# Gate and up weights of the expert loop given back and requested in halves

## What was changed

Each of the gate and up transfers is split by chunks into two of 0.5 MB: chunks 0 to 3 and chunks 4 to 7. A new count `s_gh_ps` is raised when the first four chunks of a step have been multiplied; the first halves are requested on it, the second halves on `s_gu_ps` as before. ACT requests the first up half at the head of `follow`, ahead of the copy of the turned hidden rows, and the second half where the whole stood. PE waits for all eight transfers before a step's first product. The semaphore `s_rtab_set` is dropped, and its one use counts on `s_lt_done`.

```diff
+        c_halves = (slice(0, KC // 2), slice(KC // 2, KC))
...
             def load_gate_up(a, k, e):
-                sp.dma_start(wgu[a][:, k, 0, :, :], w_gate[ds(e), :, :].rearrange("a (p c) f -> p (a c) f", c=KC)).then_inc(gu_in[a], 16)
-                sp.dma_start(wgu[a][:, k, 1, :, :], w_up[ds(e), :, :].rearrange("a (p c) f -> p (a c) f", c=KC)).then_inc(gu_in[a], 16)
+                for c in c_halves:
+                    sp.dma_start(wgu[a][:, k, 0, c, :], w_gate[ds(e), :, :].rearrange("a (p c) f -> p (a c) f", c=KC)[:, c, :]).then_inc(gu_in[a], 16)
+                    sp.dma_start(wgu[a][:, k, 1, c, :], w_up[ds(e), :, :].rearrange("a (p c) f -> p (a c) f", c=KC)[:, c, :]).then_inc(gu_in[a], 16)
...
             def gate_up_weights(it, a):
-                sp.wait_ge(s_gu_ps, 1 + it * 2 + a)
-                for k in range(2):
-                    sp.dma_start(wgu[a][:, k, 0, :, :], w_gate[ds(it * 4 + (2 * a + k)), :, :].rearrange("a (p c) f -> p (a c) f", c=KC)).then_inc(gu_in[a], 16)
+                for part, freed in zip(c_halves, (s_gh_ps, s_gu_ps)):
+                    sp.wait_ge(freed, 1 + it * 2 + a)
+                    for k in range(2):
+                        sp.dma_start(wgu[a][:, k, 0, part, :], w_gate[ds(it * 4 + (2 * a + k)), :, :].rearrange("a (p c) f -> p (a c) f", c=KC)[:, part, :]).then_inc(gu_in[a], 16)
...
+            pool.sem_inc(s_gh_ps, 2)
...
-            def up_weights(it, a):
+            def up_weights(it, a, second):
                 j = it * 2 + a
-                act.wait_ge(s_gu_ps, 1 + j)
+                part = c_halves[second]
+                act.wait_ge((s_gh_ps, s_gu_ps)[second], 1 + j)
                 for k in range(2):
-                    act.dma_start(wgu[a][:, k, 1, :, :], w_up[ds(it * 4 + (2 * a + k)), :, :].rearrange("a (p c) f -> p (a c) f", c=KC)).then_inc(gu_in[a], 16)
+                    act.dma_start(wgu[a][:, k, 1, part, :], w_up[ds(it * 4 + (2 * a + k)), :, :].rearrange("a (p c) f -> p (a c) f", c=KC)[:, part, :]).then_inc(gu_in[a], 16)
...
             def follow(it, a, nxt=True, turn=True, up=True):
+                if up:
+                    up_weights(*later(it, a, 3), 0)
                 hid_turned(it, a)
                 if nxt:
                     exp_gate(*later(it, a, 1))
                 if up:
-                    up_weights(*later(it, a, 3))
+                    up_weights(*later(it, a, 3), 1)
...
             exp_gate(0, 0)
-            up_weights(1, 0)
+            up_weights(1, 0, 0)
+            up_weights(1, 0, 1)
...
                 if c0 == 0:
                     pe.wait_ge(s_xt_done, 1 + j * 2 + 2)
-                    pe.wait_ge(gu_in[a], it * 64 + 64)
+                    pe.wait_ge(gu_in[a], it * 128 + 128)
                 for c in range(c0, c1):
                     for k in range(2):
                         last = mm(gu_bank[a][half[k], :], xT[:, a, c, half[k]], wgu[a][:, k, :, c, :], start=c == 0, stop=c == KC - 1)
+                    if c == KC // 2 - 1:
+                        last.then_inc(s_gh_ps, 1)
...
-            dve.memset(rtab[32:33, :], 1.0).then_inc(s_rtab_set, 1)
+            dve.memset(rtab[32:33, :], 1.0).then_inc(s_lt_done, 1)
```

More of the change, by code:

```diff
@@ L379, in program @@
         s_mT_act = sem("mT_act")
-        s_rtab_set = sem("rtab_set")
+        s_gh_ps = sem("gh_ps")
         s_passed = sem("passed")
@@ L1105, in _ @@
             pe.wait_ge(s_small_in, 112)
-            pe.wait_ge(s_rtab_set, 1)
+            pe.wait_ge(s_lt_done, 1)
             mm(PB[7][0:SH, 0:384], rtab, relm[:, 0:384], start=True, stop=True).then_inc(s_rel_ps, 1)
             turn_rows(3)
-            pe.wait_ge(s_lt_done, 16)
+            pe.wait_ge(s_lt_done, 17)
             sample_bias(0)
@@ L1700, in _ @@
             weighted_rows(2)
-            dve.wait_ge(s_rtab_set, 1)
+            dve.wait_ge(s_lt_done, 1)
             dve.wait_ge(s_small_in, 112)
```

## The computation

```python
def expert_block(args):
    xi, e = args            # 128 x 1024 rows of one block, its expert
    return (jax.nn.silu(xi @ w_gate[e]) * (xi @ w_up[e])) @ w_down[e]
...
# w_gate, w_up: (64, 1024, 256); w_down: (64, 256, 1024); all float32, 1 MB for each expert
```

## The kernel as it stood

| what | before |
|---|---|
| time, median of 3 runs | 1523.11 us (1516.17 to 1616.9) |
| the profiled execution's own time | 1508.95 us |
| its span | 1507.3 us |
| PE busy | 1309.1 us (87%) |
| DVE, ACT, POOL busy | 620.4, 365.6, 237.1 us |
| chain that ended last, by engine | PE 68%, DMA 20%, DVE 7% |
| of that, DMA of the up weights | 19% |
| bytes moved by DMA | 275.13 MB, mean 183 GB/s |

### One profiled run, no edit

One profiled execution on the slowest core, in us unless ns is written; L12 is line 12 of the kernel. 1 busy time (PEld: TensorE's weight loads), 2 busy tenths in 40 slices (PEclk: granted clock), 3 DMA queues, 4 the chain that ended last, 5 costly groups with the idle time before them and its releaser, 6 DMA issues.

```text
span 1507.3 us, 22562 instructions
## 1 busy us (share of the span) xinstructions
PE 1309.1 (87%) x7688; PEld 715.7 (47%) x7688; DVE 620.4 (41%) x1667; ACT 365.6 (24%) x938; POOL 237.1 (16%) x362
## 2 busy tenths in 40 slices
PE   6999999999999999999997897687877797797881
PEld 5566575665656647556475655232322232232220
DVE  3453644536545365354653125542232232222225
ACT  2243422334323243233333111011111111111112
POOL 3401112111121111211211000141111111111100
PEclk9999999999999999999998698699998898999995
DMA  9321202211122112221113501699999999999985
GB/s 255 49 59 45 71 14 71 58 42 51 37 71 58 42 30 57 71 57 38 40 39 128 193 30 67 251 387 419 410 418 397 418 397 380 420 402 407 403 327 193
DMA packets 125254, 275.13 MB, mean 183 GB/s; under 512 B 21660, under 2 KB 93526, under 8 KB 100502
## 3 DMA queue, kind: packets, MB, share of 16 engines
q1 hardware_dynamic: 104150, 196.21, 36.6%
q10 hardware_dynamic: 8912, 63.31, 10.2%
q0 software_dynamic: 12160, 15.19, 3.2%
HBM read 272.43 MB, written 27.87 MB: 199 GB/s over the span
## 4 chain that ended last, share of the span: by engine, by line
PE 68%; DMA 20%; DVE 7%; issue 2%; ACT 1%; POOL 1%; ACTq 0%; DVEq 0%; POOLq 0%; SPq 0%
DMA arena<-in_w_up 19%; PE PB L1199 12%; PE PB L1167 11%; PE PB L1619 11%; PE PB L1141 4%; PE PB L1524 4%; PE PB L1243 3%; PE PB L1307 2%; PE PB L1335 2%; PE PB L1639 1%; PE PB L1162 1%; PE PB L1121 1%; PE PB L1455 1%; PE PB L1206 1%; PE PB L1415 1%
## 5 line engine op out<-in xcount | busy, mean ns | idle before, releaser
L1619 PE MATMUL PB<-arena 128*64 128x512 f32 x1024 | 264.1, 664 | 81.2 <-DMA arena<-in_w_up 72.6
L1619 PEld LDWEIGHTS PB<-arena 128*64 128x64 f32 x1024 | 76.4, 152 | 241.5 <-issue 148.2
L1199 PE MATMUL PB<-arena 128*128 128x384 f32 x512 | 190.2, 512 | 0.0
L1167 PE MATMUL PB<-arena 128*128 128x512 f32 x384 | 172.1, 598 | 0.0
L959 ACT ACTIVATE arena<-PB 128x512 f32<-128x512 f32 (+3 forms) x116 | 60.0, 521 | 403.9 <-PE PB L1627 212.9
L2174 DVE TENSOR_SCALAR arena<-arena 128x256 f32<-128x256 f32 x32 | 9.4, 295 | 329.7 <-ACT arena L1020 329.6
L1639 PE MATMUL PB<-arena 128*64 128x512 f32 x512 | 118.2, 604 | 10.6 <-issue 6.9
L1199 PEld LDWEIGHTS PB<-arena 128*128 128x128 f32 x512 | 97.4, 198 | 58.4 <-issue 11.7
L1167 PEld LDWEIGHTS PB<-arena 128*128 128x128 f32 x384 | 70.4, 190 | 80.4 <-issue 79.8
L701 POOL TENSOR_TENSOR arena<-arena 128x128 f32<-128x128 f32 (+1 forms) x40 | 18.1, 454 | 462.0 <-DVE arena L1786 462.0
L1639 PEld LDWEIGHTS PB<-arena 128*64 128x64 f32 x512 | 35.1, 138 | 70.5 <-issue 63.3
(11 more groups left out here) (452 smaller groups left out, 2007.9 us busy)
## 6 DMA issues: line engine op xcount, KB each, us to landing
arena<-in_w_gate SPq DMA_DIRECT2D x64, 1024.0 KB, 10.4
arena<-in_w_down SPq DMA_DIRECT2D x64, 1024.0 KB, 17.3
arena<-in_w_up ACTq DMA_DIRECT2D x60, 1024.0 KB, 14.7
arena<-in_w_in SPq DMA_DIRECT2D x58, 512.0 KB, 5.6
Sb<-in_state_dn SPq DMA_DIRECT2D x8, 512.0 KB, 4.1
out<-Sb POOLq DMA_DIRECT2D x8, 512.0 KB, 3.9
arena<-in_w_out SPq DMA_DIRECT2D x1, 4096.0 KB, 13.4
arena<-in_w_up SPq DMA_DIRECT2D x4, 1024.0 KB, 8.5
```

The source lines that it names most:

```text
L1167: done = mm(PB[g][:, :], wch[:, c, g, :], hT[:, c, 0:TP], start=c == 0, stop=c == KC - 1)
L1199: last = mm(row_bank[n][0:R, 0:3 * P], hT[:, c, n * P:n * P + R], wrow[:, c, :, :].rearrange("p g k -> p (g k)"), start=c == 0, stop=c == ...
L1619: last = mm(gu_bank[a][half[k], :], xT[:, a, c, half[k]], wgu[a][:, k, :, c, :], start=c == 0, stop=c == KC - 1)
```

## Timing with the edit

The kernel now needs 0.78% more time.

The changed kernel took 1523.23 us (median of 7 runs, 1521.38 to 1529.08) against 1512.22 us for the kernel before, timed with it. The two medians lie 11.0 us apart; the ratio is 1.0078 of before, 95% interval 1.0049 to 1.0107, which is 11.8 us slower. The 1523.11 us that stood before the change was the median of three runs and lay high; over seven runs before is at 1512.22.

The account below looks back on a forecast made before the run. The prediction took the expert loop to be bound by DMA moving weights. From 1523 us it took 12 us for closed holes and added 3 us for shorter packets: 1514 us, range 1488 to 1544 us.

Parts of the forecast that it names:

- The loop is bound by moving weights: In the expert loop, DMA engines are busy in nearly every slice, averaging 405 GB/s of 421; PE waits for weights.
- The price of short packets: 3 us: In the expert loop, 134 MB of gate and up weights at 417 GB/s instead of 421 cost 3 us.
- The slices below full rate are late requests: In the expert loop, slices below 421 GB/s come from late weight requests; holes are about 16 us over 430 us.
- Early requests close three quarters of the holes, 12 us: In the expert loop, requesting a step's first 2 MB some 4 us sooner closes 12 us of about 16 us.
- More issues cost nothing: In the expert loop, more issues on the queues and ACT fall beside DMA time and cost nothing.
- The strongest way to slower: reads with gaps, 10% below the full rate: Gate and up reads of 4 KB with 4 KB gaps add about 35 us, giving 1546 us; slower by over 2%: 0.08.
- The base: The whole kernel's time before the change, taken as 1523 us, from which the forecast's terms were counted.

## Review

### Why the prediction was wrong

The forecast was 1514 us. From 1523 us it took off 12 us, since asking for half of a step's gate and up weights sooner was to close the holes (slices in which the DMA engines move less than their full 421 GB/s), and it added 3 us for packets half as long. The kernel came out 11.8 us slower than the kernel before (1.0078, interval 1.0049 to 1.0107). The main cause is the shorter packets: in a loop that is bound by DMA, gate and up weights in packets of 4 KB instead of 8 KB keep the engines busy longer for each byte. With short packets alone, in whole transfers at the old time, the kernel was 1.0060 of before (1.0039 to 1.0080), some 9 us; with packets of 2 KB it was 1.0173. The 12 us that were to outweigh this did not come, because the holes were in the main not made by late requests. The remaining 0.2% is within the noise.

- **The loop is bound by moving weights.** Right. The changed kernel moves 396 GB/s from 1020 to 1440 us where before moved 406; PE waits longer for up weights (88.3 against 72.6 us) and is as busy as ever (1311.8 against 1309.1 us).
- **The price of short packets: 3 us.** Mis-sized. The figure came from the last 22 us of the kernel, from ten slices chosen because they were full, in another stage with other transfers. Short packets alone cost 0.6%, some 9 us. Over 420 us of the loop, whole transfers in 4 KB packets took 2.445 us of engine time for each MB where 8 KB packets had taken 2.402: 7.2 us over the 168.2 MB moved. In the changed kernel it was 2.481: 13.1 us over 166.4 MB. Two parts are to be seen there: the median 4 KB packet took 0.159 us, where half of an 8 KB packet had taken 0.156, and 603 of some 25,800 packets took over 0.24 us (before, down weights among them, 95 of some 19,900 of 8 KB took over 0.48). What these 603 took beyond the median is 9.7 us on each of 16 engines, against 3.2 before. Why these packets took so long was not settled. On ACT's queue they crowd in the first transfer of a step. So the rest of the rise does not come from the length of the packets alone: it went away when the halves of two experts were joined into one transfer (2.444 us for each MB) and when the halves were read without gaps (2.449). In the kernel's time neither shows clearly (1.0059 and 1.0075 against 1.0078).
- **The slices below full rate are late requests.** This is the step that failed. Each expert's 64 rows hold only some 17 tokens, on the first rows. In the kernel before, with no request moved and no packet changed, seating these gathered and scattered rows 4 apart on the partitions took out all the holes (no time with fewer than 12 DMA engines at work, where there had been 18.0 us) and 1.2% of the time (0.9878). So the holes were engines with nothing to do while others, which carry the rows of the gather and scatter beside their share of the weights, were still behind. That the ones behind are those with the rows is read from the seatings, since the trace does not name a packet's engine: seated 8 apart, the holes stayed and had 7 or 8 engines at work for 15.8 us. The count fits, as an estimate. A step's 48 packets of 8 KB on each engine take 48 x 0.313 = 15.0 us (0.313 us is the mean before, without the slow packets over 0.48 us); some 69 row packets of 0.16 us a step on eight engines add 1.4 us, together 16.4 us; before, 25 steps took 406.7 us, 16.27 each. Spread over sixteen they add 0.69 us, together 15.7; 24 steps then took 379.6 us, 15.8 each.
- **Early requests close three quarters of the holes, 12 us.** Wrong for that reason, as far as the runs show: a request that comes sooner gives work to engines that have run dry, but the loop goes at the pace of those that never do. Idle engine time fell by only 3.0 us in 420, from 10.3 to 7.3, and with both halves requested at the old time it was 9.3. With the halves of both experts joined into one transfer, requesting early or late made 1.0059 or 1.0066: no difference that can be seen. With eight transfers it was 1.0078 against 1.0132, with intervals that just overlap (1.0049 to 1.0107, 1.0097 to 1.0166); there it seems that the early request hid part of what eight transfers cost when all come at the end. The chain of waits shows the same thing from the other side: PE waits for all eight transfers, and the chain passes through the second halves, asked for as late as ever and landing 24.74 us later in one step. A kernel with the rows 4 apart and the early request together was not run, so what the request would be worth without the uneven load is open.
- **More issues cost nothing.** Put at nothing without a row for it, and wrong when all come at the end: with both halves requested at the old time, eight transfers a step made 1.0132 of before and four made 1.0066 (1.0040 to 1.0092). With early requests, as in the changed kernel, no difference can be seen (1.0078 and 1.0059).
- **The strongest way to slower: reads with gaps, 10% below the full rate.** The side was right and the mechanism wrong: halves that read 0.5 MB without gaps were as slow (1.0075), and with the gaps the loop moved 396 GB/s where before moved 406, 2.5% less and not 10%.
- **The base.** The forecast was set on 1523 us, the median of three runs; over seven runs before stood at 1512.22. The profiled execution's own 1508.95 us had pointed there. That the measured 1523.23 us stands only 9 us from the forecast is luck: from 1512 us the same sum would have given 1503 us.

### What to carry to other kernels

Where a stage is bound by DMA, count engine time for each byte, not only holes: a split that halves the run of bytes in a packet is paid on every byte, and here a surcharge of under 2% of engine time for each byte cost 0.6% of the kernel, half as much as closing every hole gained. Before holes are put down to late requests, count how many engines work in them: here at least 4 of 16 never stopped, evening out the load closed every hole, and asking sooner took 3.0 us off 10.3 us of idle time. A price should be read from transfers of the same kind in the same stage, not from the full slices of another.

### What the runs showed of the hardware that was not expected

- With each 1 MB gate and up transfer of the kernel before cut into two by partitions, 0 to 63 and 64 to 127, the loop ran at half the rate: 207 GB/s over 300 us with all engines busy where before had 405, 8 KB packets of 0.62 us instead of 0.31, and 1937.93 us for the kernel.
- Which partitions the few real rows of a gather and a scatter lie on was worth 1.2% of the kernel, though the rows' packets are only some 4% of the time of all DMA packets in the loop: seated 4 apart, 0.9878 of before; seated 8 apart, 1.0017.
- The price of packets followed their number: in whole 1 MB transfers at the old time, 0.6% for 128 more packets in each, 1.73% for 384 more.
